# A hybrid decoder layer on eight cores: which core of a pair takes the late tokens, and how many expert gathers the early one keeps in flight

**Profiler page.** How to read it: one execution, slowest core, us unless ns; L and a number is a source line. 1 busy time by engine, 2 the same in 40 slices (tenths; PEclk the granted TensorE clock), 3 DMA queues, 4 the chain that set the end, 5 groups by cost and what they waited for, 6 DMA issues and landing times.

```text
span 473.7 us, 6840 instructions; the slowest of 8 cores (459.2 to 473.7 us)
## 1 busy us (share of the span) xinstructions
PE 303.9 (64%) x2542; PEld 141.0 (30%) x2542; DVE 247.6 (52%) x644; ACT 119.8 (25%) x329; POOL 110.3 (23%) x135
## 2 busy tenths in 40 slices
PE   3486977888899986868640964544545555545454
PEld 1365755776555443334220211000000000000000
DVE  0357659775686533117999983333333333333333
ACT  0449685446754122012121110000000000000000
POOL 1281000017400000001760003333323333333330
PEclk9998788979999999979955795555555555555556
DMA  3953454236533889994999997888888999999864
GB/s 78 274 185 109 138 147 130 82 99 192 136 90 88 189 201 408 415 421 202 295 338 331 340 374 248 272 259 255 259 272 248 259 255 261 254 273 263 261 221 158
DMA packets 20840, 109.91 MB, mean 232 GB/s; under 512 B 2752, under 2 KB 4256, under 8 KB 10688
## 3 DMA queue, kind: packets, MB, share of 16 engines
q0 software_dynamic: 9504, 67.11, 46.1%
q1 hardware_dynamic: 10880, 42.09, 28.2%
q10 hardware_dynamic: 416, 0.20, 0.2%
HBM read 109.03 MB, written 0.26 MB: 231 GB/s over the span
## 4 chain that ended last, share of the span: by engine, by line
DMA 40%; issue 5%; PE 4%; POOL 4%; DVE 2%; another core or an unknown queue 0%; POOLq 0%; DVEq 0%
DMA arena<-in_peer_uv_dram,arena 40%; POOL arena L1875 3%; PE ps L1710 2%; PE ps L1654 1%; PE ps L1682 0%; POOLq L1625 0%; POOL arena L1881 0%; DVE arena L1775 0%; PE ps L1664 0%; DVE arena L1774 0%; DVE arena L1768 0%; DVE arena L1841 0%; DVE arena L1853 0%; PE ps L1675 0%
## 5 line engine op out<-in xcount | busy, mean ns | idle before, releaser
L1710 PE MATMUL ps<-arena 128*64 128x512 f32 x256 | 112.6, 978 | 113.4 <-DVE arena L1841 113.3
L1848 DVE CUSTOM_DVE_ANT_0 arena<-arena 128x1024 f32<-128x1024 f32 x64 | 78.4, 1225 | 117.2 <-DMA arena<-in_peer_uv_dram,arena 117.0
L1875 POOL DMA_INDIRECT arena<-in_peer_uv_dram,arena x62 | 74.4, 1200 | 253.9 <-DVE arena L1797 99.0
L1710 PEld LDWEIGHTS ps<-arena 128*64 128x64 f32 x256 | 20.4, 191 | 205.7 <-issue 205.7
L1750 ACT ACTIVATE arena<-arena 128x1 f32<-128x1 f32 x64 | 13.0, 203 | 199.1 <-DVE arena L1848 199.1
L481 PE MATMUL ps<-arena 128*128 128x65 f16 (+2 forms) x408 | 35.9, 250 | 9.0 <-DVE arena L1218 7.2
L481 PEld LDWEIGHTS ps<-arena 128*128 128x128 f16 (+1 forms) x408 | 28.6, 105 | 17.9 <-issue 10.4
L1585 POOL TENSOR_TENSOR arena<-arena,consts 128x256 f32<-128x256 f32 x20 | 14.4, 751 | 70.7 <-PE ps L530 59.8
L1218 DVE SCALAR_TENSOR_TENSOR arena<-arena 128x1024 f16<-128x1024 f32 (+1 forms) x18 | 20.7, 1149 | 12.9 <-ACT arena L975 12.8
L1841 DVE TENSOR_SCALAR arena<-consts,arena 128x64 f32<-128x64 f32 x64 | 19.9, 311 | 0.0
L975 ACT ACTIVATE arena<-arena 128x1024 f16<-128x1024 f32 (+1 forms) x18 | 17.6, 976 | 2.1 <-DMA arena<-in_w_in_dram 2.0
(11 more groups left out here) (332 smaller groups left out, 418.8 us busy)
## 6 DMA issues: line engine op xcount, KB each, us to landing
arena<-in_w_in_dram SPq DMA_DIRECT2D x18, 512.0 KB, 4.1
arena<-in_w_gate_dram SPq DMA_DIRECT2D x16, 512.0 KB, 5.5
arena<-in_w_q_dram SPq DMA_DIRECT2D x8, 1024.0 KB, 21.6
arena<-in_w_out_dram SPq DMA_DIRECT2D x8, 512.0 KB, 16.6
arena<-in_mla_w_o_dram SPq DMA_DIRECT2D x4, 512.0 KB
arena<-in_rw_w_o_dram SPq DMA_DIRECT2D x4, 512.0 KB
arena<-in_peer_uv_dram,arena POOLq DMA_INDIRECT x66, 7.4
arena<-in_xT_dram SPq DMA_DIRECT2D x4, 256.0 KB, 8.3
```

Source lines behind the costliest of these rows:

```text
L1710: last = pe.matmul(ps[HALF[b], 5 + b], weights[:, j % 4], rows[s][:, D + b * T:D + (b + 1) * T], start=False, stop=j == PICKS - 1)
L1848: dve.tensor_tensor_reduce(junk, rows[s][:, 0:D], xrep, 1.0, 0.0, ALU.mult, ALU.add, dots[:, j:j + 1]).then_inc(dot_done, 1)
L1875: pool.indirect_dma_start(rows[s], None, io["peer_uv"], bass.IndirectOffsetOnAxis(ap=index[:, j:j + 1], axis=0)).then_inc(row_ld[s], 16)
```

**Timings so far.**

- median of three runs: 473.75 us
- profiled execution, its own time: 475.55 us
- span of the profiled execution, slowest core (4): 473.7 us
- spans of cores 0, 2, 4, 6 (early blocks): 472.5, 469.7, 473.7, 472.8 us
- spans of cores 1, 3, 5, 7 (late blocks): 462.6, 461.7, 459.4, 459.2 us
- granted clock, early / late cores: 0.742 to 0.757 / 0.857 to 0.882
- core 4: busy PE / DVE / ACT / POOL: 303.9 / 247.6 / 119.8 / 110.3 us
- core 4: share of the chain of waits that is gather DMA: 40%
- core 4: gathers, median from issue to landing: 7.4 us
- core 4: first and last start of a whole gather: 223.5 and 451.4 us
- core 1: first and last start of a whole gather: 277.2 and 400.2 us

**Computes.**

```python
h = h + mixed @ w_out                       # mixed: gated sum of the two causal branches
hn = rms_norm(h, norm2_w)
# peer_ffn
q = (xt @ peer_w_query).reshape(T, 8, 2, 128)
sc = einsum("thpd,hpnd->thpn", q, peer_sub_keys)
# ... top 16 of each half, top 16 of their 256 sums: 8 heads x 16 experts for each token
u = peer_u[idx]                             # rows of 1024 floats
act = gelu(einsum("td,ted->te", x_blk, u))
y = einsum("te,ted->td", g * act, peer_v[idx])
```

**Change tried.** Two edits. The core's number picks the other set of blocks: even cores have blocks 4 to 7, odd cores 0 to 3. And in the early program gather j waits for the landing of j - 2 where j is even and of j - 3 where j is odd, in place of j - 2 always.

```diff
-    paced, IN_FLIGHT = k.window < T, 2
+    paced = k.window < T
...
                 if paced and j >= NROWS:
-                    landing, at_least = row_slot(j - IN_FLIGHT)
+                    landing, at_least = row_slot(j - 2 - j % 2)
                     pool.wait_ge(row_ld[landing], at_least)
...
 def chunk_of(core):
 
-    return NCORES // 2 + core // 2 if core % 2 else core // 2
+    return core // 2 if core % 2 else NCORES // 2 + core // 2
```

**Forecast.** Memory shared by a pair of cores, not an engine, was taken as the bound. The early core at 290 GB/s ends near 459 us; the late one loads until 459 and with its tail ends at 469: forecast 469.5 us, range 464 to 477.

**After the run.** Change in run time: -1.2%.

The kernel with both edits takes 468.31 us (median of 4 runs, 467.47 to 469.90) where before took 473.71 us (also 4 runs, 473.32 to 474.52): a ratio of 0.988, 95% interval 0.985 to 0.9909. The page of its slowest core has a span of 466.6 us; that execution's own time is 468.93 us.

A forecast was written before the change was run, and what follows sets the result against it.

The forecast's parts named there:

- A shared ceiling near 664 GB/s, and the wait only shares it out: Both cores of a pair: 656 GB/s together gathering freely, 664 with the early one held to two gathers in flight.
- An even finish at 465 us: Pair from 300 us: 103 MB at 664 GB/s end at 455 us; about 10 us more put both cores at 465.
- Two or three in flight close half of the gaps, 290 GB/s: Early core's gathers: turns close half the gaps in a DMA share of 0.90, raising 263 GB/s to some 290.
- Early core at 459, late core at 469: Ends of the cores: early near 459 us; late has 4 MB left, loads until 459 and with its tail ends at 469.
- The early core's sum: Early core from 300 us: 43.3 MB at 290 GB/s take 149 us, to 449, and it ends near 459.
- 3 us at the end of the queue, on a core that no longer ends last: Early core's end: gather 63 waits for 60, not 61, so about 3 of 5.3 us idle on the issuing engine go.
- The swap costs the late core 1 us: Swapped parities: freely gathering, odd cores got 331 GB/s against 325, so the late core may lose 1%, about 1 us.
- The way to slower, the early core at 325 GB/s and a late one at 477 us: Two and a half in flight fill the queues; late core gets 339 GB/s until 433 us, then 400; slower 0.19.

**Why the prediction held, and which of its steps missed.**

The change makes the kernel 1.2% faster, 473.71 to 468.31 us (ratio 0.988, 0.985 to 0.9909), and the cause is its waits by turns (a gather with an even number waits for the one two before, an odd one for the one three before), not the swap of cores. With the turns alone the ratio was 0.9922 (0.9887 to 0.9957): the early cores, which ended last, ended at 464.4 in place of 470.4 us on average, and the late ones, which share the pair's memory rate, at 466.0 in place of 461.3. With the swap alone it was 1.0016 (0.9979 to 1.0052). Two separate things bring this, and one of them is a single wait. The gathers are counted from 0 to 63, and the last two are split into half gathers; these no longer wait for the last whole one, 61, but for 60: with that single wait moved and nothing else, the early cores ended at 467.3 us and the ratio was 0.994 (0.990 to 0.998). The other is the step between gathers, 3.93 in place of 4.04 us, 4.4 us over 40 gathers. It shows in the early cores' spans, and in the time it is not shown: with the turns but the last wait as before, early cores gained 2.3 us, late ones lost 5.1, and the time's ratio was 0.9973 (0.9936 to 1.001), not told from none.

The forecast was 469.5 us, range 464 to 477, faster. Step by step:

- **A shared ceiling near 664 GB/s, and the wait only shares it out: right.** From 300 to 400 us cores 0 and 1 moved 263 + 401 GB/s before, 395 + 267 after, 338 + 340 with three gathers in flight and 291 + 376 with the turns taken by twos: 662 to 678 in all four, and 650 to 679 over every pair of every run. The HBM Reference of the Trainium skill, section "Specifications (TRN2)", says that two cores of a pair share one memory's bandwidth, about 716 GB/s; the traces agree in kind, and 679 GB/s is the most that they show from 300 to 400 us. The same section gives about 425 GB/s to a core that streams alone; with three in flight a late core whose partner had ended got 419.
- **An even finish at 465 us: right.** The spans after are 460.6 to 466.6 us.
- **Two or three in flight close half of the gaps, 290 GB/s: wrong, and the step that failed.** The prediction saw that an odd gather follows its even one at once, and still sized the gain by the average allowance and by the DMA share. The rate went to 267 GB/s and the share fell from 0.90 to 0.81, so what was missing in the share was no measure of what could be gained. j - 2 and j - 3 by turns name the same gather twice, so two are released by one landing and none by the next, and a pair needs a whole trip of 7.15 us and 0.74 us of reissue: 3.9 us for each gather, whatever the average allowance. Spread as two waits of each kind, the same allowance gave a step of 3.67 us and 291 GB/s, the rate that was forecast; with three always in flight it was 3.10 us and 338 GB/s.
- **Early core at 459, late core at 469: each too far out, by 4 to 5 us, and the near hit is luck in good part.** The measured means are 463.6 and 464.4. The kernel that did reach the forecast rate, with the turns taken by twos, had its early cores at 454.6 and its late ones at 468.0 us and took 472.76 us, 3.3 us more than the forecast. So the median came within 1.2 us because two misses worked against each other: the rate stayed low, which kept the late cores from falling behind, and the 469 us of a span were taken for the time, though the time lies some 2 us above the longest span (475.55 against 473.7 us before, 468.93 against 466.6 after). The early core's sum is too long besides. With the measured rate it gives 43.3 MB / 267 GB/s and 10 us from 300 us on, 472 us and not 463.6: the gain at the end of the queue isn't in it, and at the old 263 GB/s it already gives 474.6 where core 0 ended at 472.5.
- **3 us at the end of the queue, on a core that no longer ends last: size right, weight wrong.** The half gathers come 3.2 us sooner behind gather 60 (11.2 to 8.0 us). But early and late cores end level, so most of these microseconds count: with the last wait put back and the turns kept, the early cores ended at 467.8 in place of 464.4 us and the ratio to before was 0.9973 in place of 0.9922 (the two were measured on different chips, and the intervals overlap), and moved alone that wait gave 0.994. The idle time of 5.3 us on GpSimd, by which it was sized, is still 5.2 us after; the gain is seen in the distance from gather 60, not in the wait.
- **The swap costs the late core 1 us: not seen.** With the swap alone the late cores ended at 460.9 against 461.3 us and the time's ratio was 1.0016 (0.9979 to 1.0052), which can't rule out 1 us in the time. The 331 against 325 GB/s that it was read from were one stretch of 20 us on one pair.
- **The way to slower, the early core at 325 GB/s and a late one at 477 us: right as a mechanism, in another kernel.** (By its own terms the sum comes to 480 us and not 477: 14.5 MB are left at 433 us, which take 36 us at 400 GB/s, and 10 us follow.) With three gathers always in flight the early core took 338 GB/s, the late ones ended at 476.3 us on average, and the time was 479.98 us, ratio 1.0119. With turns the queues do not fill.

**What to carry to other kernels.**

Where two cores share a memory that is full, the pace of one is a means to make both end together, and the best pace of those tried is the one at which their spans meet, not the fastest: here about 267 GB/s for the early core, while 291 and 338 make it end 13 and 47 us before its partner and gain nothing that shows or lose. An allowance of transfers in flight has to be worked out as a sequence of releases: two waits on one landing make a burst and then a hole. And at the end of a paced queue look for a wait that still holds back the last, smaller transfers; moving it is worth one landing, here 3.1 us of the early cores' span and a ratio of 0.994 in the time for one edited wait.

**What the runs showed of the hardware that was not expected.**

Three gathers in flight instead of two raise an early core by 28%, 264 to 338 GB/s, in competition with a late core that has many more out: its median from issue to landing is 38 us and that of the early core 8.9 us. With both at a DMA share of 0.99 they get equal rates (338 and 340 GB/s), so how deep the queue is beyond full did not decide the share; only a hole in the shallow one gives the deep one more (401 against 263).

A trip is longer than its bytes. Before, no whole gather of an early core (128 rows of 8 KB, 1.05 MB) whose landing the trace has took less than 5.8 us from issue to landing, and the median was 7.3 to 7.4 us; the fastest half gather (0.52 MB) took 4.4 us. Whole gathers of core 4, then half gathers of core 2:

```profile
DMA to landing us min/median/max: 5.8/7.4/37.5
...
DMA to landing us min/median/max: 4.4/5.9/6.3
```

By the Trainium skill's page "DMA: Bandwidth & Descriptors", section "Anatomy of one DMA", which puts a fixed 2.0 us on each DMA from GpSimd beside bytes / 436e3, an estimate would be 2.0 + 2.4 = 4.4 us for a whole gather and 2.0 + 1.2 = 3.2 us for a half one. The trace has 1.2 to 1.4 us more at the least, beside a partner that gathers too. On core 1 of the changed kernel the bytes thin out from 352 GB/s between 341 and 342 us to 180 and then 49 in the next two microseconds, while the dot product that waits for them starts at 343.37. That lag and the start-up are in each trip, and a gather issued behind one that is nearly through lands 4.9 us after it, while the second of the pair lands 3.0 us after the first.

Pairs of gathers released together seem to cost the two cores a little of their common rate; each kernel was profiled once. From 300 to 400 us the four pairs of cores moved 663 to 667 GB/s before (660 to 671 with the swap alone and with the last wait alone), 659 to 665 with both edits, 656 to 661 with the turns alone and 650 to 663 with the turns and the last wait as before; with the turns taken by twos it was 662 to 667 again, and with three always in flight 674 to 679. The 1.4% less on average in the kernel with the old last wait (656 against 665) may be part of why its late cores ended 5.1 us later while the early ones gained only 2.3 us. The late cores' DMA share is 1.00 to 1.01 in all of these runs but the one with three in flight, so a late core may have no room to use the early one's hole; that was not tried.
